# A decoder step on one core: the first half unit behind a norm takes all high parts before all low parts, and one weight cast moves behind the norm's shifts

## The diff under test

In the first half unit behind a norm (six places: the input projection of layer 1 and the MLP of both layers, each for both halves of the rows), all high weight and low weight products with the high input come first, each chunk as soon as ScalarE's shift of it is done; then all high weight products with the low input. On ScalarE the fourth weight cast of the stage (`up_high(3)`, `next_high(3)`) stands behind the eight shifts of the first half's norm instead of ahead of them. Nothing else differs.

```diff
--- before.py
+++ after.py
@@ -677,14 +677,27 @@
                                        start=(k == 0 and y is hi and x is WH[slot]), stop=(k == KC - 1 and y is lo))
                 return mm
 
-            def half_unit(i, s, u, slot, ev, hi, lo, rows, ready=None):
+            def high_first(out, slot, rows, ready, aff):
+
+                for k in range(KC):
+                    pe.wait_ge(ln_aff, aff + k)
+                    for w in (WH[slot], WL[slot]):
+                        pe.matmul(out, w[:, k, :], AXh[:, k, rows], start=(k == 0 and w is WH[slot]), stop=False)
+                for k in range(KC):
+                    pe.wait_ge(a_ready, ready + k)
+                    mm = pe.matmul(out, WH[slot][:, k, :], AXl[:, k, rows], start=False, stop=(k == KC - 1))
+                return mm
+
+            def half_unit(i, s, u, slot, ev, hi, lo, rows, ready=None, aff=None):
 
                 h = i // 6
                 if h == 0:
                     pe.wait_ge(lo_done[s], u + 2)
                 if ev is not None:
                     pe.wait_ge(*ev)
-                for k in range(KC):
+                if aff is not None:
+                    mm = high_first(HALF[i % 4][:, 0:rows.stop - rows.start], slot, rows, ready, aff)
+                for k in range(KC if aff is None else 0):
                     if ready is not None:
                         pe.wait_ge(a_ready, ready + k)
                     mm = products(HALF[i % 4][:, 0:rows.stop - rows.start], slot, hi, lo, k, rows.start, rows.stop)
@@ -728,7 +741,8 @@
                     j = i % 6
                     ev = (half_ea, l * 24 + i - 3) if i > 3 else (half_ed, l * 24 + i - 3) if l > 0 else None
                     half_unit(i, j % 2, use(j % 2, j // 2), P1_SLOT[j], ev, AXh, AXl, p1_rows(i),
-                              ready=x0 + KC * (i // 6) if j == 0 else None)
+                              ready=x0 + KC * (i // 6) if j == 0 else None,
+                              aff=(4 * l - 2 + i // 6) * KC + 1 if l > 0 and j == 0 else None)
 
                 for i in range(6):
                     p1_half(i)
@@ -1147,7 +1161,8 @@
                         half_unit(i, t % 2, use(t % 2, phase_use(t % 2, MLP) + t // 2), tail[t],
                                   (half_ea, l * 24 + 9 + i) if i > 3 else (half_ed, l * 24 + 9 + i), AXh, AXl,
                                   half_of(l, i // 6),
-                                  ready=l * READY + 41 + KC * (i // 6) if t == 0 else None)
+                                  ready=l * READY + 41 + KC * (i // 6) if t == 0 else None,
+                                  aff=(4 * l + i // 6) * KC + 1 if t == 0 else None)
 
                 apart(pe, started)
                 for s in range(2):
@@ -1673,8 +1688,8 @@
                 up_high(1)
                 up_high(2)
                 ln_root(4 * l)
+                ln_shift(4 * l, 0, KC)
                 up_high(3)
-                ln_shift(4 * l, 0, KC)
                 up_high(4)
                 up_high(5)
 
@@ -1742,8 +1757,8 @@
                 next_high(1)
                 next_high(2)
                 ln_root(4 * l + 2)
+                ln_shift(4 * l + 2, 0, KC, parts=l + 1 < DEPTH)
                 next_high(3)
-                ln_shift(4 * l + 2, 0, KC, parts=l + 1 < DEPTH)
                 next_high(4)
                 next_high(5)
 
```

## The computation

```python
z = x @ w_in                                   # 1024 -> 7240
...
x = _layernorm(ALPHA * x + mix, ln1_g, ln1_b)
hdn = jnp.square(jax.nn.relu(x @ w_up))        # 1024 -> 4096
return _layernorm(ALPHA * x + hdn @ w_down, ln2_g, ln2_b)

def _layernorm(x, g, b):
    xc = x - mean(x)
    return xc * rsqrt(mean(xc * xc) + LN_EPS) * g + b
```

## Where the time went without the edit

| | |
|---|---|
| time, median of 3 runs | 2239.43 us (2236.26 to 2243.29) |
| profiled execution: time, span | 2236.89 us, 2234.8 us |
| granted TensorE clock, mean | 0.991 |
| TensorE matmul busy | 2154.4 us (96%) |
| VectorE, ScalarE, GpSimd busy | 51%, 38%, 48% |
| weight cast L1226 on ScalarE | 290 times, 1048 ns each |
| low part of weights L537 on GpSimd | 1160 times, 830 ns each, four a weight |
| load of a column of w_up into ST, issue to landing | 4.0 us (median of 64) |
| load of a column of w_in into ST, issue to landing | 3.8 us (median of 114) |

### Profiler output for the unedited kernel

How to read it: one execution, slowest core, us unless ns; L and a number is a source line. 1 busy time by engine, 2 the same in 40 slices (tenths; PEclk the granted TensorE clock), 3 DMA queues, 4 the chain that set the end, 5 groups by cost and what they waited for, 6 DMA issues and landing times.

```text
span 2234.8 us, 45210 instructions
## 1 busy us (share of the span) xinstructions
PE 2154.4 (96%) x17071; PEld 2039.8 (91%) x17087; DVE 1143.7 (51%) x2221; ACT 838.7 (38%) x1521; POOL 1071.3 (48%) x1318
## 2 busy tenths in 40 slices
PE   7999999999999999999999999999999999999997
PEld 7998899987699999999999889999877989999996
DVE  2789555546665512122477895555567472212125
ACT  4245344435414423222243544444353252223133
POOL 4543333356565345555644333333665644556461
PEclk9999999999999999999999999999999999999998
DMA  5422222148723123222333322222685322232231
GB/s 145 146 77 74 67 58 66 58 161 293 274 76 104 57 81 89 85 85 85 108 86 126 87 73 57 67 57 67 223 307 199 104 76 66 85 94 85 85 102 52
DMA packets 331215, 239.52 MB, mean 107 GB/s; under 512 B 10648, under 2 KB 310920, under 8 KB 331064
## 3 DMA queue, kind: packets, MB, share of 16 engines
q1 hardware_dynamic: 303768, 152.85, 24.2%
q0 software_dynamic: 21248, 77.07, 9.5%
q10 hardware_dynamic: 6048, 7.48, 1.0%
HBM read 232.42 MB, written 4.96 MB: 106 GB/s over the span
## 4 chain that ended last, share of the span: by engine, by line
PE 86%; DVE 3%; DMA 3%; ACT 3%; issue 3%; POOL 2%; ACTq 0%; SPq 0%; DVEq 0%; POOLq 0%
PE PS L676 63%; PE PS L657 9%; PE PS L1036 3%; PE PB L946 2%; POOL WL L537 2%; PE PB L919 2%; PE PB L1088 1%; PE PB L1048 1%; PE PB L799 1%; PE PB L931 1%; DVE X L1826 1%; DMA ST<-in_w_down_dram 1%; PE PB L834 1%; ACT WH L1226 1%; DMA KVB<-in_cache_k_dram,IDXH 1%
## 5 line engine op out<-in xcount | busy, mean ns | idle before, releaser
L537 POOL TENSOR_TENSOR WL<-ST,WH 128x256 fp32r<-128x256 f32 x1160 | 926.3, 830 | 1029.4 <-ACT WH L1226 1029.0
L1226 ACT CAST WH<-ST 128x1024 fp32r<-128x1024 f32 x290 | 303.5, 1048 | 810.3 <-PE PS L676 655.4
L676 PE MATMUL PS<-AXh,WH 128*128 128x280 f32 (+2 forms) x2656 | 576.9, 298 | 2.5 <-POOL WL L537 2.4
L676 PE MATMUL PS<-AXl,WH 128*128 128x280 f32 (+2 forms) x2656 | 554.5, 290 | 0.0
L676 PE MATMUL PS<-AXh,WL 128*128 128x280 f32 (+2 forms) x2656 | 553.6, 290 | 0.0
L676 PEld LDWEIGHTS PS<-AXh,WH 128*128 128x128 f32 x2656 | 416.3, 189 | 10.7 <-issue 5.9
L676 PEld LDWEIGHTS PS<-AXl,WH 128*128 128x128 f32 x2656 | 420.8, 189 | 0.0
L676 PEld LDWEIGHTS PS<-AXh,WL 128*128 128x128 f32 x2656 | 419.4, 189 | 0.0
L676 PE MATMUL PS<-AHh,WH 128*128 128x280 f32 (+1 forms) x1152 | 242.5, 292 | 0.0
L676 PE MATMUL PS<-AHl,WH 128*128 128x280 f32 (+1 forms) x1152 | 240.2, 290 | 0.0
L676 PE MATMUL PS<-AHh,WL 128*128 128x280 f32 (+1 forms) x1152 | 239.4, 289 | 0.0
(11 more groups left out here) (300 smaller groups left out, 3085.9 us busy)
## 6 DMA issues: line engine op xcount, KB each, us to landing
ST<-in_w_in_dram SPq DMA_DIRECT2D x114, 512.0 KB, 3.8
ST<-in_w_up_dram SPq DMA_DIRECT2D x64, 512.0 KB, 4.0
ST<-in_w_down_dram SPq DMA_DIRECT2D x64, 512.0 KB, 3.5
ST<-in_w_conv_out_dram SPq DMA_DIRECT2D x16, 512.0 KB, 3.5
ST<-in_w_attn_out_dram SPq DMA_DIRECT2D x16, 512.0 KB, 3.6
ST<-in_w_o_dram SPq DMA_DIRECT2D x16, 512.0 KB, 3.6
XIN<-in_x_prompt_dram ACTq DMA_DIRECT2D x4, 512.0 KB, 7.8
o_y_dram<-NAT ACTq DMA_DIRECT2D x3, 512.0 KB, 2.7
```

The costliest lines, as they stand in the source:

```text
L537: e = pool.tensor_tensor(WL[slot][:, k:k + 2, :], ST[s][:, k:k + 2, :], WH[slot][:, k:k + 2, :].bitcast(F32), ALU.subtract)
L676: mm = pe.matmul(out[:, h, 0:w], x[:, k, :], y[:, k, r0 + w * h:r0 + w * h + w], start=(k == 0 and y is hi and x is WH[slot]), stop=(k == ...
L1226: act.copy(WH[slot][:, :, :], ST[s][:, :, :]).then_inc(hi_done[s], 1)
```

## On the chip

Change in run time: +0.61%.

The changed kernel took 2254.02 us (median of 14 runs, 2251.77 to 2259.88) against 2241.59 us for the kernel before in the same rounds (14 runs, 2235.02 to 2250.28): plus 12.4 us. The ratio is 1.0061, with a 95% interval of 1.0051 to 1.0071, so the change made the kernel slower.

A forecast was written before the change was run, and what follows sets the result against it. The prediction took TensorE, busy 96% of the span, to bound the kernel. Gains and costs summed to plus 3 to 5 us per norm, three times, plus 9 to 15, giving 2250 us, range 2242 to 2259.

The forecast's parts named there:

- What it wins: First half unit behind a norm: shifts end near 721.0 instead of 723.6 us, the half unit about 2.5 to 3 us earlier.
- high parts first: Product order in the first half unit: adds little to the gain, as eight low products now stand behind the last shift.
- What it costs: Cast 3 moved behind the shifts: weight 5 lands near 729.2, squares near 731 instead of 727.69, root near 737, about 3 us later.
- The sum: Gains and costs together: plus 3 to 5 us per norm, three times, plus 9 to 15 us.
- a little more: TensorE, after waiting some 7 us for the variance, may lose further time at the lower clock; no size given.
- The way to the other side: Weight 5 already landed at its cast, early finish kept, about 2231 us; faster by over 0.3% had chance 0.08.
- the early finish: First half unit behind a norm done about 2.5 to 3 us earlier, kept if weight 5 has already landed.

## Review

### Why the prediction was right

The prediction was 2250 us with a range of 2242 to 2259, slower; measured were 2254.02 us against 2241.59, plus 12.4 us, ratio 1.0061 (1.0051 to 1.0071).

**The main cause.** The weight cast that was moved behind the norm's eight shifts released its staging buffer late, so the load of the weight two places on landed late, and ScalarE, which runs in order, stood idle at that weight's cast (6.37 us at the first norm) with the squares of the second half's norm queued behind it. TensorE then waited for their sum: 17.9 us at the three norms, where it had waited 2.6. (The prediction started from 7.1 us of this wait as standing where the change acts; 4.5 of them belong to the program's last norm, before and after.) With the cast alone moved and the products in their old order the kernel took 2256.31 us, ratio 1.0065 (1.0051 to 1.0079); with the whole change kept, but the cast that stood waiting for its load placed behind the squares, 2237.43 us, ratio 0.9980 (0.9970 to 0.9991), although the load still landed as late. The same placing in the kernel before made no clear change (1.0008, 0.9997 to 1.0018). So it is a cast that waits ahead of the squares that costs, not the late weight by itself nor the place of its cast by itself.

That ScalarE cannot run the squares ahead of a cast that waits is also what the Trainium skill states, in "PSUM — Partial Sum Buffer", section "Engine vs sequencer instructions": ScalarE's queue is strict FIFO. The trace agrees: from 725.54 to 731.91 us ScalarE ran nothing, though the half unit that waited for its evacuation was done by 725.26 us and VectorE's centring, which the squares need, by 728.37 us.

**What it wins.** The prediction had the shifts end near 721.0 us and the first half unit 2.5 to 3 us earlier. Less the 2.62 us by which the first norm's root came later in the profiled execution of the changed kernel, the last shift ended at 723.66 - 2.62 = 721.04, and the half unit 2.75 us earlier. At the other two norms, which the prediction took to be alike, it was 1.85 and 2.36 us. That high parts first adds little also held: behind the first norm the half unit ended 11.68 us behind the root in the new order and 11.62 us in the old one, both with the cast moved (12.56 and 11.62 at the second norm, 11.47 and 11.45 at the third). With the cast not moved the new order cost a little, 1.0012 (1.0001 to 1.0024): there the half unit behind the first norm ended 15.48 us behind the root, 1.05 us later than before, with all eight low products behind the last shift.

**What it costs.** The prediction followed the moved cast through its subtraction, the buffer that this frees, the load into it and the cast of that load to the squares. These steps came as laid out at the first norm, each time less 2.62 us: the sixth load landing near 729.2 (cast started at 729.29), the squares near 731 (731.02), the second root near 737 (737.45), and TensorE waiting some 7 us for the variance (6.80).

**The sum.** It was plus 3 to 5 us at each of three norms. The distance between the roots of a norm's two halves grew by 3.25, 2.78 and 3.68 us, 9.71 together. More lies behind the second root, where TensorE came out of its idle time at the lower clock: from that root to the evacuation of the half unit behind it (L1686 or L1305 before, L1701 or L1320 after) the changed kernel took 3.90, 4.02 and 3.98 us, the one before 3.09, 3.06 and 3.02, together plus 2.73. 9.71 + 2.73 = 12.44 us, 4.1, 3.7 and 4.6 a norm, from one profiled execution of each kernel. Up to the end of the second half's first half unit another 0.82 us came in at the first and third norm, where that unit, in the new order, waits 0.31 us for a shift: 13.3 us in all. From the first root to the end these two executions differ by 13.7 us; the medians differ by 12.4, and the ratio of 1.0061 stands for 13.7. So the sum accounts for the loss, and that 12.44 meets 12.4 so closely is chance. With the cast alone moved the same two parts were 9.74 and 4.70 us, 14.4 together, against 14.6 between the medians. The prediction called the second part "a little more"; it is a fifth of the loss. Lines of busy time by stretch show the clock, first one of the kernel before, then two of the changed kernel (after the length: busy time of TensorE, its weight loads, VectorE, ScalarE and GpSimd; then granted clock, DMA share and GB/s):

```profile
733.40:738.50 5.10, 5.07 (x37) 4.98 (x38) 4.76 (x8) 1.68 (x5) 0.00 (x0) 1.00 0.21 64
```
```profile
732.00:738.70 6.70, 0.00 (x0) 0.00 (x0) 4.67 (x6) 5.21 (x9) 3.20 (x4) 0.72 0.38 104
738.70:744.00 5.30, 5.27 (x28) 5.01 (x29) 4.85 (x8) 0.53 (x2) 0.00 (x0) 0.71 0.20 61
```

Behind the wait for the variance the granted clock was 1.00 before and 0.71 after.

**The way to the other side** was that the sixth weight had already landed, for 2231 us. The 6.37 us idle until its load landed rule it out for the change as made; with that cast placed behind the squares the kernel came to 2237.43 us, so not all of the gain reached the end. Between the roots of a norm's two halves that kernel won 6.76 us over the three norms against the one before; the medians differ by 4.3 us, and the ratio of 0.9980 stands for 4.5. Most of the difference lies behind the second root: up to the end of the second half's first half unit that kernel took 1.62, 0.00 and 1.30 us longer than the one before, and there TensorE waited 1.45 us for shifts at the first norm and 0.87 us at the third, where the kernel before had no such wait. 6.76 - 2.92 = 3.84 us; from the first root to the end the two profiled executions differ by 3.7. So the early finish is not kept whole even without the late load: TensorE overtakes the shifts of the second half.

### What to carry to other kernels

Before an instruction on an in-order engine is moved back, follow the buffer that it releases: with two buffers, a consumer moved back delays the load of the weight two places on, and everything queued behind that weight's next consumer waits too. Here a cast moved back by 6.8 us freed its buffer some 6.4 us later, and the cast of a weight that had been there in time stood waiting for 6.37 us. Keep an instruction that may wait for a load behind, not ahead of, the short ones that a serial chain such as a norm needs. And look one stage further than the wait that a change removes: a gain of 2.75 us at the first half unit behind the first norm only made TensorE arrive earlier at the next wait.

### What the runs showed of the hardware

In a norm VectorE's scales (by the reciprocal of the root) and subtractions (for the low part) of 128x280 took about twice as long while GpSimd subtracted weights: in the kernel before, 0.94 to 0.97 us for the subtractions that ran beside GpSimd and 0.44 to 0.45 for the others. The same instruction in VectorE's timeline of the kernel before, with GpSimd at work from 715.30 to 718.52 us, and in that of the changed one, with GpSimd idle:

```profile
716.10 0.94 DVE L1850 TENSOR_TENSOR AXl<-X,AXh 128x280 fp32r<-128x280 f32 x1 [1.40 <-ACT X L1269]
```
```profile
717.49 0.45 DVE L1865 TENSOR_TENSOR AXl<-X,AXh 128x280 fp32r<-128x280 f32 x1 [0.17 <-ACT X L1284]
```

The Trainium skill, "SBUF — State Buffer", section "SBUF: two separate sides", has VectorE instructions with two SBUF inputs and GpSimd instructions that read SBUF exclude each other for the whole instruction. These two lines agree with it, 0.94 against 0.45 us. Not every such instruction slowed as much: a VectorE add of two SBUF inputs of the same size (XS, the sum of the chunks) took 0.52 us at 708.80 us, in the middle of a stretch of GpSimd's subtractions, and 0.45 without them. No run here was made to isolate it. The moved cast had cleared GpSimd out of the shifts' way: counted from the root, the shifts began 1.24 us earlier than before and the last one ended 2.67 us earlier. That GpSimd's absence gives the second part of this is argued from these lines, not shown by a run.

TensorE's clock also showed a gain that did not count. In the kernel before, the scattered waits of the first half unit behind the first norm were followed by 5.6 us at a granted clock of 0.50, which is 1.2 GHz; in the changed kernel that stage kept 1.00 at the first norm (2.4 GHz), and the eight low products took 1.18 us:

```profile
720.20:725.80 5.60, 5.17 (x21) 4.90 (x21) 4.41 (x12) 5.55 (x11) 1.07 (x2) 0.50 0.31 86
```
```profile
718.98:724.00 5.02, 3.22 (x17) 2.08 (x16) 4.56 (x12) 4.80 (x12) 0.00 (x0) 1.00 0.02 6
```

At the second norm it did not last: the granted clock was 0.50 over the eight low products, and they took 2.07 us. The wait of 6.80 us behind the first norm was followed by the lower clock at another place.
